# A routed two-layer decoder kernel: token rows looked up by token number instead of copied into expert blocks

## The chip, the core and the metric

The kernel runs on one core of one Trainium2 chip. A core has five engines that run side by side: TensorE (PE in the profile, its weight loads PEld), VectorE (DVE), ScalarE (ACT), GpSimd (POOL) and SyncE (SP), and 16 DMA engines that all queues share. The metric is the device time of one execution in microseconds. Large tensors stand in device memory (HBM); on chip, tiles have 128 partitions.

## What is computed

Two layers of a causal decoder over 256 tokens of width 1024. Layer 0 is attention and a dense SwiGLU; layer 1 is a gated linear recurrence and eight routed experts, of which each token uses two. The change lies in the experts:

```python
def moe_swiglu(h, w_router, w_gate, w_up, w_down):
    t = h.reshape(N, D)                       # N = 256, D = 1024
    logits = (t @ w_router).astype(jnp.float32)
    top_v, top_e = lax.top_k(logits, 2)
    gates = jax.nn.softmax(top_v, axis=-1)
    ...
    # each expert's rows, in blocks of 128:
    # (silu(xb @ w_gate[e]) * (xb @ w_up[e])) @ w_down[e],  1024 -> 3584 -> 1024
    y = yb.reshape(P, D)[dest] * g_sorted[:, None].astype(t.dtype)
    out = jax.ops.segment_sum(y, tok_sorted, num_segments=N)
```

The reference's router, evaluated on its inputs, gives the eight experts 68, 70, 56, 52, 63, 81, 55 and 67 rows, 512 together. The kernel takes them in "places": expert 0 at place 0, then the others by falling count, so places 1 to 7 hold 81, 70, 67, 63, 56, 55 and 52 rows.

## The kernel before

**Weights.** All weights go through one stream of units of 1 MB (128 partitions x 2048 floats x 4 bytes). SP loads a unit into one of seven buffers `raw` (line 387), once the unit seven before it has been split. ACT copies it to `w_hi` in two halves (lines 749 and 754) and DVE writes the remainder `w_lo` (lines 1169 and 1174), in three slots; a slot is free when TensorE has finished the unit that stood in it. TensorE multiplies a unit by both parts of the tokens: three matmuls of 512 columns for each (lines 1808 to 1810), or two for the "small" experts of at most 64 rows, whose two parts lie side by side (lines 1814 and 1815).

**Phases.** An expert has 28 units for gate and up, and 14 for down. Expert 0's gate and up come first (`block_pair(at, ...)` for `at` 0 to 13, two units each). Then seven phases of 42 units follow: down of one expert interleaved with gate and up of the next. The order of places is 0, 5 (small), 1, 2, 6 (small), 3, 7 (small), 4; the last down ends the program. At the end of each gate and up part TensorE transposes the next expert's 128 rows from `xrow` (`row_transposes`, line 2315).

**Rows.** GpSimd prepares the rows, in program order. Early on it writes zeros to the HBM tensor `sent` (16 blocks of 512 KB) and to parts of `done` (lines 507 to 514). After the router it scales the tokens into `U` (line 554), works out each token's two row numbers (561 to 573), multiplies `U` by the norm's gain (578), and scatters `U` twice into `sent`, by four indirect DMAs (583). It then makes the table of turns that tells SP which expert comes when (586 to 600, semaphore `rounds_in`), and some smaller tables (601 to 615). For each phase, `fetch` (624, 625) reads the block of 128 rows from `sent` into `xrow`, by two DMAs of 256 KB; small experts read their 64 rows twice. When ACT has copied an expert's result into `ybuf` (1038), GpSimd stores it to `done`: a large one by one DMA of 512 KB (650, 665, 673, 675), a small one by two of 256 KB, the second of which adds (634, 636). At the end four indirect DMAs read the rows of `done` back for each token (686), and the last expert's result is added by a matmul.

The order is that of the code on each engine; semaphores join the engines. In the listing `free[b]` is the semaphore on which a PSUM bank is given back, `TR` is bank 4.

Of the kernel before, what the change touches and what calls it, by code (L numbers as in the profile page):

```python
# [17 lines left out]
TT = 2  # L18
# [58 lines left out]
OVER_BLOCK = 6  # L77
LAST_BLOCK = FIRST_BLOCK[LAST_PLACE]
# [60 lines left out]
def build(nc, x, positions, g_mix, g_ffn, g_final, w_in_attn, w_out_attn, attn_sinks, w_in_rec,  # L139
# [3 lines left out]
    with ctx:  # L143
# [54 lines left out]
        half_row = sb("half_row", [P, 2, 14], I32)  # L198
        nrounds = sb("nrounds", [P, 2], I32)
# [56 lines left out]
        sent = nc.dram_tensor("sent", [(2 * NE + 1) * CAP, D], F32).ap()  # L256
# [61 lines left out]
        rows_set, rows_sent, row_block = sem("rows_set"), sem("rows_sent"), sem("row_block")  # L318
        tab_set, counted = sem("tab_set"), sem("counted")
# [39 lines left out]
        Y_FREED = (13, 14)  # L359
        ZEROED = 2 * NE - 1 + NE + 1 + NE - SMALL_FROM  # L360
# [94 lines left out]
        def _(pool):  # L455
# [36 lines left out]
            for m in range(2):  # L492
# [4 lines left out]
                for c, (place, small) in enumerate(BEHIND_LOOP):  # L497
# [3 lines left out]
                pool.iota(half_row[:, m, 13:14], pattern=[[0, 1]], base=FIRST_BLOCK[BEHIND_LOOP[1][0]] - 1,  # L501
                          channel_multiplier=0).then_inc(tab_set, 1)
            pool.wait_ge(unit_done, 20)
            pool.memset(zeros, 0.0).then_inc(zero_set, 1)
            pool.wait_ge(zero_set, 1)
# [4 lines left out]
            for q in range(SMALL_FROM, NE):  # L510
                r = FIRST_BLOCK[q] * CAP + HALF
                pool.dma_start(done[r:r + HALF, :], zeros[0:HALF]).then_inc(zeroed, 16)
            pool.wait_ge(zeroed, 16 * ZEROED)
            pool.dma_start(sent[2 * NE * CAP:, :], zeros).then_inc(y_stored, 16)
# [38 lines left out]
            for t in range(TT):  # L553
                pool.tensor_scalar(U[:, t, :], X[:, t, :], ss[:, 3, 4 + t:5 + t], None, ALU.mult).then_inc(u_done, 1)
            pool.wait_ge(counted, 1)
# [19 lines left out]
            pool.wait_ge(gain_row_in, 16)  # L575
            for t in range(TT):
                pool.wait_ge(u_done, TT + t)
                pool.tensor_tensor(U[:, t, :], U[:, t, :], gain_row, ALU.mult).then_inc(u_done, 1)
            pool.wait_ge(u_done, 2 * TT)
            pool.wait_ge(y_stored, 16)  # L580
# [15 lines left out]
            for m in range(2):  # L596
                behind = 2 * FIRST_BLOCK[BEHIND_LOOP[0][0]]
                link(pool.tensor_scalar(half_row[:, m, 0:1], over[:, 0:1], float(2 * OVER_BLOCK + m - behind),
                                        float(behind), ALU.mult, ALU.add))
            pool.tensor_copy(nrounds[:, 1:2], nrounds[:, 0:1]).then_inc(rounds_in, 1)  # L600
            link(pool.tensor_scalar(row_f[:, 1], row_f[:, 0], LAST_BLOCK * CAP - 0.5, None, ALU.is_lt))
# [15 lines left out]
            sent_h = sent.rearrange("(r p) d -> p r d", p=HALF)  # L617
# [3 lines left out]
            def fetch(lower, upper):  # L621

                pool.wait_ge(rows_sent, 16 * 2 * TT)
# [42 lines left out]
            for q in range(4):  # L666
                past = rounds_past + FFN_UNITS * (1 + q)
                if q < 3:
                    pool.wait_ge(unit_done, before * FFN_UNITS + past)
                    fetch(ahead_of[q + 1][0] + 1, ahead_of[q + 1][1] + 1)  # L670
# [1750 lines left out]
```

## Time and profile before

| | us |
|---|---|
| median of three runs | 1438.3 (1437.0 to 1439.32) |
| profiled execution, its own time | 1438.36 |
| its span, first to last instruction | 1436.6 |

| engine | busy us | share of span |
|---|---|---|
| TensorE matmul | 1402.4 | 98% |
| VectorE | 1203.6 | 84% |
| ScalarE | 999.9 | 70% |
| GpSimd | 137.0 | 10% |

The table is of the whole program. The routed experts take the stretch from about 520 us to the end; before it stand attention, the dense layer and the recurrence. The time of the profiled execution lies 1.8 us above its span and within 0.1 us of the median. Matmuls overlap in the records: one of 512 columns is shown with some 390 ns, and the next starts sooner than that.

### The profile page before, as it was taken

Reading aid. Unit: us, or ns where it says so; the run is one execution under the profiler, and the core shown is the slowest. Engines: PE = TensorE matmul, PEld = TensorE weight load, DVE = VectorE, ACT = ScalarE, POOL = GpSimd, SP = SyncE. Lnnn points to the kernel's source line nnn. Section 1 sums busy time; section 2 is a strip of 40 time slices with the busy share of each in tenths; the row PEclk is TensorE's granted clock in tenths of the full one; section 3 lists DMA queues with packets and bytes.
Section 4 is the critical chain, followed back from the end, with each engine's and each line's share of the span. In section 5 each row is a group of like instructions: output and inputs, shape, how many; then the busy total and the mean of one; then the engine's idle time right before and its main releaser. Section 6 shows DMA issues by size and latency. Waiting matters only on the chain.

```text
span 1436.6 us, 19266 instructions
## 1 busy us (share of the span) xinstructions
PE 1402.4 (98%) x6739; PEld 1153.3 (80%) x6739; DVE 1203.6 (84%) x1455; ACT 999.9 (70%) x1245; POOL 137.0 (10%) x187
## 2 busy tenths in 40 slices
PE   8999999999999999999999999999999989999997
PEld 6768888888988888878888788888888768887876
DVE  7776644554897679999989989999989989999898
ACT  7556344444632577788878878788878878888785
POOL 1000400000144058100000000000000000000002
PEclk9999999999999999999999999999999999999999
DMA  9514798555442459999999999999999999999994
GB/s 336 193 60 162 273 412 284 193 176 176 162 162 91 160 184 355 372 413 410 409 398 412 408 385 413 407 391 414 407 392 413 408 386 413 408 412 413 396 416 158
DMA packets 135886, 460.85 MB, mean 321 GB/s; under 512 B 9208, under 2 KB 18480, under 8 KB 121456
## 3 DMA queue, kind: packets, MB, share of 16 engines
q1 hardware_dynamic: 126752, 433.09, 78.4%
q0 software_dynamic: 7168, 25.43, 4.9%
q10 hardware_dynamic: 1872, 1.12, 0.3%
q8 instruction: 54, 0.88, 0.3%
q14 instruction: 40, 0.33, 0.1%
HBM read 438.90 MB, written 20.71 MB: 320 GB/s over the span
## 4 chain that ended last, share of the span: by engine, by line
PE 61%; DMA 14%; DVE 12%; ACT 3%; issue 3%; DVEq 0%; SPq 0%; ACTq 0%
PE bank L1808 17%; PE bank L1810 17%; PE bank L1809 17%; DMA raw<-in_w_gate_moe_dram 5%; DMA raw<-in_w_up_moe_dram 5%; DVE w_lo L1174 5%; DVE w_lo L1169 4%; DMA raw<-in_w_down_moe_dram 4%; PE bank L1814 2%; PE bank L1815 2%; ACT w_hi L749 2%; PE bank L2188 1%; PE bank L2013 1%; ACT w_hi L754 1%; DVE work L1433 1%
## 5 line engine op out<-in xcount | busy, mean ns | idle before, releaser
L749 ACT ACTIVATE w_hi<-raw 128x1024 fp32r<-128x1024 f32 x411 | 436.0, 1061 | 360.4 <-PE bank L1810 264.1
L1169 DVE TENSOR_TENSOR w_lo<-raw,w_hi 128x1024 fp32r<-128x1024 f32 x411 | 506.5, 1232 | 155.3 <-ACT w_hi L749 152.5
L1174 DVE TENSOR_TENSOR w_lo<-raw,w_hi 128x1024 fp32r<-128x1024 f32 x411 | 508.3, 1237 | 0.3 <-ACT w_hi L754 0.3
L1808 PE MATMUL bank<-w_hi,t_hi 128*128 128x512 f32 (+1 forms) x1088 | 431.8, 397 | 5.3 <-DVE w_lo L1169 2.3
L754 ACT ACTIVATE w_hi<-raw 128x1024 fp32r<-128x1024 f32 x411 | 429.7, 1046 | 0.5 <-DMA raw<-in_w_in_attn_dram 0.5
L1809 PE MATMUL bank<-w_lo,t_hi 128*128 128x512 f32 (+1 forms) x1088 | 422.7, 389 | 0.0
L1810 PE MATMUL bank<-w_hi,t_hi 128*128 128x512 f32 x672 | 263.2, 392 | 0.0
L1808 PEld LDWEIGHTS bank<-w_hi,t_hi 128*128 128x128 f32 x1088 | 205.4, 189 | 48.9 <-issue 4.2
L1809 PEld LDWEIGHTS bank<-w_lo,t_hi 128*128 128x128 f32 x1088 | 205.3, 189 | 41.1 <-issue 1.0
L1810 PE MATMUL bank<-w_hi,t_lo 128*128 128x512 f32 (+1 forms) x472 | 182.4, 386 | 0.0
L1808 PE MATMUL bank<-w_hi,h_hi 128*128 128x512 f32 x408 | 163.0, 399 | 3.3 <-DVE w_lo L1169 2.9
L1810 PE MATMUL bank<-w_hi,h_lo 128*128 128x512 f32 x408 | 159.7, 391 | 0.0
L1809 PE MATMUL bank<-w_lo,h_hi 128*128 128x512 f32 x408 | 159.1, 390 | 0.0
L1810 PEld LDWEIGHTS bank<-w_hi,t_hi 128*128 128x128 f32 x672 | 126.7, 189 | 27.5
L1810 PEld LDWEIGHTS bank<-w_hi,t_lo 128*128 128x128 f32 x472 | 88.6, 188 | 18.3
L1808 PEld LDWEIGHTS bank<-w_hi,h_hi 128*128 128x128 f32 x408 | 76.7, 188 | 22.3 <-DVE w_lo L1169 5.2
L1810 PEld LDWEIGHTS bank<-w_hi,h_lo 128*128 128x128 f32 x408 | 76.6, 188 | 16.5
L1809 PEld LDWEIGHTS bank<-w_lo,h_hi 128*128 128x128 f32 x408 | 76.7, 188 | 14.7
L1814 PE MATMUL bank<-w_hi,h_hi 128*128 128x512 f32 x168 | 67.8, 404 | 6.7 <-ACT ST L1054 3.0
L1815 PE MATMUL bank<-w_lo,h_hi 128*128 128x512 f32 x168 | 66.1, 393 | 0.0
L1814 PEld LDWEIGHTS bank<-w_hi,h_hi 128*128 128x128 f32 x168 | 31.5, 188 | 18.9 <-DVE w_lo L1169 7.7
L1814 PE MATMUL bank<-w_hi,t_hi 128*128 128x512 f32 x112 | 43.7, 390 | 0.0
(347 smaller groups left out, 1343.8 us busy)
## 6 DMA issues: line engine op xcount, KB each, us to landing
raw<-in_w_gate_moe_dram SPq DMA_DIRECT2D x112, 1024.0 KB, 13.7
raw<-in_w_up_moe_dram SPq DMA_DIRECT2D x112, 1024.0 KB, 13.6
raw<-in_w_down_moe_dram SPq DMA_DIRECT2D x112, 1024.0 KB, 13.7
raw<-in_w_in_rec_dram SPq DMA_DIRECT2D x16, 1024.0 KB, 5.6
raw<-in_w_gate_dense_dram SPq DMA_DIRECT2D x14, 1024.0 KB, 5.3
raw<-in_w_up_dense_dram SPq DMA_DIRECT2D x14, 1024.0 KB, 5.4
raw<-in_w_down_dense_dram SPq DMA_DIRECT2D x14, 1024.0 KB, 5.0
raw<-in_w_in_attn_dram SPq DMA_DIRECT2D x8, 1024.0 KB, 15.2
```

Of the source, the lines that this page charges most:

```text
L749: act.activation(w_hi[:, (u - 1) % SPL, half], raw[:, r, half], ACT.Copy).then_inc(hi_half, 1)
L754: act.activation(w_hi[:, (u - 1) % SPL, half], raw[:, r, half], ACT.Copy).then_inc(hi_done, 1)
L1169: dve.tensor_tensor(w_lo[:, s, half], raw[:, r, half], w_hi[:, s, half].bitcast(F32), ALU.subtract).then_inc(lo_half, 1)
L1174: dve.tensor_tensor(w_lo[:, s, half], raw[:, r, half], w_hi[:, s, half].bitcast(F32), ALU.subtract).then_inc(lo_done, 1)
L1433: dve.tensor_tensor(hb, hb, bank[up_bank][:], ALU.mult).then_inc(free[up_bank], 1)
L1808: pe.matmul(o, lh, rh, start=start, stop=False)
L1809: pe.matmul(o, lh, rl, start=False, stop=False)
L1810: return pe.matmul(o, ll, rh, start=False, stop=stop)
L1814: pe.matmul(o, packed, rh, start=start, stop=False)
L1815: return pe.matmul(o, packed, rl, start=False, stop=stop)
L2013: last = pe.transpose(bank[b][:, c * P:(c + 1) * P], rows_h[:, c // 2, c % 2, :], ident[:])
L2188: last = pe.matmul(bank[lb][0:keys, c * P // 2:(c + 1) * P // 2].rearrange("p (n h) -> p n h", h=half), kT[:, at:at + keys], qv[:, :, 1, : ...
```

## The change

`sent` is gone. The scaled tokens are written once, in token order, to `tokens_out` (256 rows and one row of zeros). What is scattered by row number is the token's number, one float for each row, into `ids` (2048 entries, first filled with 65536, which stands for "no token"). GpSimd reads `ids` back by block into `by_block` (one DMA for the 16 blocks, six for the small experts' halves), TensorE transposes that (19 columns) at `at == 6` of expert 0, ACT copies the product to `token_f`, and GpSimd makes of it the table `token_at` (for each block a column of 128 token numbers) and `slot_at` (the row of `done` that belongs to each, or a number past its end). `fetch` is now one indirect DMA that gathers rows of `tokens_out`, and large results are stored by one indirect DMA; entries past the bound are skipped in both. `done` is zeroed whole. The gain multiply and the write of the tokens stand ahead of the work on row numbers.

```diff
-            for r in range(1, 2 * NE):
-                pool.dma_start(sent[r * CAP:(r + 1) * CAP, :], zeros).then_inc(zeroed, 16)
-            for r in (*range(OVER_BLOCK, OVER_BLOCK + NE), LAST_BLOCK):
+            pool.dma_start(tokens_out[TOK:, :], zeros[0:1]).then_inc(zeroed, 16)
+            pool.dma_start(ids.rearrange("(r p) o -> r (p o)", p=CAP), empty).then_inc(zeroed, 16)
+            for r in (0, *range(2, BLOCKS)):
                 pool.dma_start(done[r * CAP:(r + 1) * CAP, :], zeros).then_inc(zeroed, 16)
...
+            pool.wait_ge(u_done, 2 * TT)
+            for t in range(TT):
+                pool.dma_start(tokens_out[t * P:(t + 1) * P, :], U[:, t, :]).then_inc(rows_sent, 16)
             pool.wait_ge(counted, 1)
...
-                    pool.indirect_dma_start(out=sent, out_offset=bass.IndirectOffsetOnAxis(ap=row_to[:, t, r:r + 1], axis=0),
-                                            in_=U[:, t, :], in_offset=None).then_inc(rows_sent, 16)
+                    pool.indirect_dma_start(out=ids, out_offset=bass.IndirectOffsetOnAxis(ap=row_to[:, t, r:r + 1], axis=0),
+                                            in_=token_id[:, t:t + 1], in_offset=None).then_inc(ids_sent, 16)
...
             pool.tensor_copy(nrounds[:, 1:2], nrounds[:, 0:1]).then_inc(rounds_in, 1)
+            pool.wait_ge(ids_sent, 16 * 2 * TT)
+            of_block = ids.rearrange("(r p) o -> r (p o)", p=CAP)
+            pool.dma_start(by_block[0:BLOCKS], of_block).then_inc(ids_in, 16)
+            for q in range(SMALL_FROM, NE):
+                r, c = FIRST_BLOCK[q], SMALL_COL + q - SMALL_FROM
+                for half in (slice(0, HALF), slice(HALF, CAP)):
+                    pool.dma_start(by_block[c:c + 1, half], of_block[r:r + 1, 0:HALF]).then_inc(ids_in, 16)
+            pool.memset(xrow, 0.0).then_inc(cleared, 1)
...
+            pool.wait_ge(free[TR], TR_FREED)
+            link(pool.tensor_scalar(slot_f[:], token_f[:, 0:BLOCKS], TOK - 0.5, float(EMPTY), ALU.is_gt, ALU.mult))
+            link(pool.tensor_tensor(slot_f[:], slot_f[:], slot_of[:], ALU.add))
+            pool.tensor_copy(slot_at[:], slot_f[:]).then_inc(slot_set, 1)
...
-                pool.dma_start(xrow[0:HALF], sent_h[:, bass.ds(lower, 1), :]).then_inc(row_block, 16)
-                pool.dma_start(xrow[HALF:CAP], sent_h[:, bass.ds(upper, 1), :]).then_inc(row_block, 16)
+                pool.tensor_tensor(token_now[:], at, unit_of[:], ALU.mult).then_inc(col_set, 1)
+                pool.wait_ge(col_set, times)
+                pool.tensor_tensor(behind_wait[:], unit_of[:], unit_of[:], ALU.mult)
+                pool.indirect_dma_start(out=xrow, out_offset=None, in_=tokens_out,
+                                        in_offset=bass.IndirectOffsetOnAxis(ap=token_now[:, 0:1], axis=0),
+                                        bounds_check=TOK, oob_is_err=False).then_inc(row_block, 16)
...
+                pool.indirect_dma_start(out=done, out_offset=bass.IndirectOffsetOnAxis(ap=slot_now[:, 0:1], axis=0),
+                                        in_=ybuf, in_offset=None, bounds_check=BLOCKS * CAP - 1,
+                                        oob_is_err=False).then_inc(y_stored, 16)
...
+                if w == 1:
+                    wait_full(TR)
+                    act.activation(token_f[:, 0:LAST_COL], bank[TR][:, 0:LAST_COL], ACT.Copy).then_inc(free[TR], 1)
...
             for at in range(2 * FB):
+                if at == 6:
+                    pe.wait_ge(ids_in, 16 * (1 + 2 * (NE - SMALL_FROM)))
+                    open_bank(TR)
+                    pe.transpose(bank[TR][:, 0:LAST_COL], by_block[:], ident[0:LAST_COL, 0:LAST_COL]).then_inc(full[TR], 1)
                 block_pair(at, t_hi, False)
```

How the order moves is shown at three places. First GpSimd, where the row numbers are ready (`row_to`). Before:

```order
L573 CAST row_to<-row_f 128x4 [waits pool_seq]
L578 TENSOR_TENSOR U<-U,work 128x1024 [waits u_done,gain_row_in,rows_set]
L578 TENSOR_TENSOR U<-U,work 128x1024 [waits u_done]
L583 DMA sent<-U,row_to 2176x1024 [waits y_stored,u_done]
L583 DMA sent<-U,row_to 2176x1024 x3
L586 TENSOR_TENSOR work<-work,iota 128x64
```

The same place now:

```order
L603 TENSOR_TENSOR rowf<-rowf 128x2 [waits pool_seq]
L605 COPY row_f<-rowf 128x2 [waits pool_seq]
L606 CAST row_to<-row_f 128x4 [waits pool_seq]
L610 DMA ids<-token_id,row_to 2048x1 [waits rows_set]
L610 DMA ids<-token_id,row_to 2048x1 x3
L613 TENSOR_TENSOR work<-work,iota 128x64
```

The two multiplies of `U` have moved up, ahead of the row numbers, with the two writes of `tokens_out` behind them; the four indirect DMAs now move one float for each row.

Second, GpSimd at the end of the table of turns, where `rounds_in` is given. Before:

```order
L595 TENSOR_SCALAR nrounds<-work 128x1 [waits pool_seq]
L598 TENSOR_SCALAR half_row<-work 128x1 [waits pool_seq] x2
L600 COPY nrounds<-nrounds 128x1 [waits pool_seq]
L601 TENSOR_SCALAR row_f<-row_f 128x4
L602 TENSOR_TENSOR row_f<-row_f 128x4 [waits pool_seq]
```

The same place now:

```order
L622 TENSOR_SCALAR nrounds<-work 128x1 [waits pool_seq]
L624 TENSOR_SCALAR col_of<-work 128x1 [waits pool_seq]
L626 COPY nrounds<-nrounds 128x1 [waits pool_seq]
L629 DMA work<-ids 16x128 [waits ids_sent]
L633 DMA work<-ids 1x16x4 x6
L634 MEMSET work 128x1024
L635 TENSOR_SCALAR row_f<-row_f 128x4
```

One small instruction has gone, and a wait, seven DMAs (into `by_block`) and a clearing of `xrow` have come.

Third, TensorE in expert 0's gate and up, where unit 12 of 28 (counted from 0) begins. Before:

```order
L1808 MATMUL bank<-w_hi,t_hi 128x512
L1809 MATMUL bank<-w_lo,t_hi 128x512
L1810 MATMUL bank<-w_hi,t_hi 128x512
L1808 MATMUL bank<-w_hi,t_hi 128x512 [waits lo_half,free3,free2]
L1809 MATMUL bank<-w_lo,t_hi 128x512
```

The same place now:

```order
L1869 MATMUL bank<-w_hi,t_hi 128x512
L1870 MATMUL bank<-w_lo,t_hi 128x512
L1871 MATMUL bank<-w_hi,t_hi 128x512
L2428 MATMUL bank<-ident,work 128x19 [waits free4,ids_in]
L1869 MATMUL bank<-w_hi,t_hi 128x512 [waits lo_half,free3,free2]
```

A transpose of 19 columns that waits for the seven DMAs (`ids_in`) stands in the row ahead of unit 12's matmuls.

## Rows read from the trace of the kernel before

**Rows 1.** The page: span, and busy time of each engine (share of span, count).

```profile
span 1436.6 us, 19266 instructions
PE 1402.4 (98%) x6739; PEld 1153.3 (80%) x6739; DVE 1203.6 (84%) x1455; ACT 999.9 (70%) x1245; POOL 137.0 (10%) x187
```

**Rows 2.** Windows, TensorE: stretch, length, busy (count), clock, DMA share, GB/s.

```profile
943.90:1051.00 107.10, 106.69 (x486) 1.00 1.02 404
1275.20:1386.70 111.50, 106.50 (x475) 0.98 1.02 409
```

**Rows 3.** Timeline, the first of each phase's row transposes: start us, us, engine, line.

```profile
594.62 1.04 PE L2315 MATMUL bank<-ident,work 128*128 128x128 f32 x8
...
697.44 1.03 PE L2315 MATMUL bank<-ident,work 128*128 128x128 f32 x8
...
810.12 1.03 PE L2315 MATMUL bank<-ident,work 128*128 128x128 f32 x8
...
928.26 1.03 PE L2315 MATMUL bank<-ident,work 128*128 128x128 f32 x8
...
1035.08 1.03 PE L2315 MATMUL bank<-ident,work 128*128 128x128 f32 x8
...
1147.25 1.03 PE L2315 MATMUL bank<-ident,work 128*128 128x128 f32 x8
...
1258.32 1.03 PE L2315 MATMUL bank<-ident,work 128*128 128x128 f32 x8
```

**Rows 4.** Timeline of GpSimd from the router on.

```profile
517.57 5.74 POOL L554 TENSOR_SCALAR U<-X,ss 128x1024 f32<-128x1024 f32 x2 [59.91 <-DVE work L1642]
...
536.39 6.62 POOL L578 TENSOR_TENSOR U<-U,work 128x1024 f32<-128x1024 f32 x2
...
551.75 0.39 POOL L586 TENSOR_TENSOR work<-work,iota 128x64 f32<-128x64 f32 x1
...
562.52 1.07 POOL L600 COPY nrounds<-nrounds 128x1 int32<-128x1 int32 x1
```

**Rows 5.** One GpSimd line: min/median/max ns, first and last start.

```profile
L572 POOL COPY row_f<-rowf x2: 186/705/1224, 529.6 to 534.8; 128x2 f32<-128x2 f32 x2
```

**Rows 6.** Timelines of TensorE, ACT and DVE: first matmul of expert 0, units 13 and 14.

```profile
522.72 0.47 PE L1808 MATMUL bank<-w_hi,t_hi 128*128 128x512 f32 x1 [1.36 <-issue]
...
554.08 1.06 ACT L749 ACTIVATE w_hi<-raw 128x1024 fp32r<-128x1024 f32 x1 [0.71 <-PE bank L1810]
...
556.80 1.06 ACT L749 ACTIVATE w_hi<-raw 128x1024 fp32r<-128x1024 f32 x1 [0.71 <-PE bank L1810]
...
560.06 1.21 DVE L1174 TENSOR_TENSOR w_lo<-raw,w_hi 128x1024 fp32r<-128x1024 f32 x1
```

**Rows 7.** Tile `sent`: landings; line 624 (a fetch): issue, ns, landings; `raw`, 520 to 600.

```profile
DMA to landing us min/median/max: 3.2/9.5/23.8
...
L624 POOL DMA_DIRECT2D work<-sent x7: 509/522/643, 578.3 to 1170.0; - x7
...
DMA to landing us min/median/max: 6.6/8.6/10.0
...
DMA to landing us min/median/max: 5.1/13.0/18.1
```

**Rows 8.** Timeline: GpSimd waits for the first half of a small result to land.

```profile
832.50 0.90 POOL L636 DMA_DIRECT2D done<-work  x1 [6.24 <-DMA done<-work]
```

**Rows 9.** Windows, all engines: after a store and a fetch at 1051, and beyond; 540 to 550.

```profile
1055.00:1065.00 10.00, 10.00 (x46) 8.27 (x45) 7.04 (x7) 5.42 (x7) 0.00 (x0) 1.00 1.03 344
1065.00:1110.00 45.00, 44.69 (x202) 36.56 (x201) 44.17 (x45) 38.52 (x46) 0.00 (x0) 1.00 1.02 413
...
540.00:550.00 10.00, 9.22 (x41) 7.28 (x40) 10.00 (x8) 6.77 (x8) 8.79 (x5) 1.00 0.66 202
```

**Rows 10.** Timeline of TensorE, last phase; window behind that pause (busy, clock, DMA share, GB/s).

```profile
1326.91 0.49 PE L1814 MATMUL bank<-w_hi,h_hi 128*128 128x512 f32 x1 [3.02 <-ACT ST L1054]
...
1328.00:1332.00 4.00, 4.00 (x14) 0.57 1.03 417
```

More of the change, by code:

```diff
@@ L77 @@
 OVER_BLOCK = 6
+BLOCKS = 2 * NE
+SMALL_COL = BLOCKS
+LAST_COL = BLOCKS + NE - SMALL_FROM
+EMPTY = 65536
 LAST_BLOCK = FIRST_BLOCK[LAST_PLACE]
@@ L255, in build @@
         zeros = w_at(9216, D)
-        sent = nc.dram_tensor("sent", [(2 * NE + 1) * CAP, D], F32).ap()
+        by_block = work[0:LAST_COL, 12288:12288 + CAP]
+        empty = work[0:BLOCKS, 10240:10240 + CAP]
+        tokens_out = nc.dram_tensor("tokens_out", [TOK + 1, D], F32).ap()
+        ids = nc.dram_tensor("ids", [BLOCKS * CAP, 1], F32).ap()
         done = nc.dram_tensor("done", [2 * NE * CAP, D], F32).ap()
@@ L595, in _ @@
             link(pool.tensor_scalar(nrounds[:, 0:1], over[:, 0:1], float(NE), 1.0, ALU.mult, ALU.add))
[L596 to L599, printed above, removed]
+            behind = SMALL_COL + BEHIND_LOOP[0][0] - SMALL_FROM
+            link(pool.tensor_scalar(col_of[:, 0:1], over[:, 0:1], float(OVER_BLOCK - behind), float(behind), ALU.mult,
+                                    ALU.add))
             pool.tensor_copy(nrounds[:, 1:2], nrounds[:, 0:1]).then_inc(rounds_in, 1)
+            pool.wait_ge(ids_sent, 16 * 2 * TT)
[6 more added lines that the diff above has]
+            pool.memset(xrow, 0.0).then_inc(cleared, 1)
             link(pool.tensor_scalar(row_f[:, 1], row_f[:, 0], LAST_BLOCK * CAP - 0.5, None, ALU.is_lt))
@@ new lines, in _, with fetch @@
+            pool.wait_ge(rows_sent, 16 * TT)
+            pool.wait_ge(cleared, 1)
+            pool.wait_ge(slot_set, 1)
+            def fetch(col, times):
+                at = token_at[:, col:col + 1] if isinstance(col, int) else token_at[:, bass.ds(col, 1)]
+                pool.tensor_tensor(token_now[:], at, unit_of[:], ALU.mult).then_inc(col_set, 1)
[4 more added lines that the diff above has]
+                                        bounds_check=TOK, oob_is_err=False).then_inc(row_block, 16)
@@ L669, in _ @@
                     pool.wait_ge(unit_done, before * FFN_UNITS + past)
-                    fetch(ahead_of[q + 1][0] + 1, ahead_of[q + 1][1] + 1)
+                    place, small = BEHIND_LOOP[q + 1]
+                    fetch(SMALL_COL + place - SMALL_FROM if small else LAST_COL if place == LAST_PLACE else FIRST_BLOCK[place],
+                          before + (4 + q))
                 results_ready(before + (2 + q))
                 if q == 0:
-                    pool.dma_start(done_v[:, bass.ds(before + FIRST_BLOCK[LOOP_PLACE - 1], 1), :], ybuf).then_inc(y_stored, 16)
+                    store_large(before + FIRST_BLOCK[LOOP_PLACE - 1], before + 2)
                 elif q == 2:
-                    pool.dma_start(done_v[:, bass.ds(ahead_of_third + 1, 1), :], ybuf).then_inc(y_stored, 16)
+                    store_large(FIRST_BLOCK[BEHIND_LOOP[1][0]], before + 3)
                 else:
@@ L2371, in _ @@
             with pe.Fori(0, before) as i:
-                n.enter(i, {k: c for k, c in dict(ROUND, row=32).items() if k[:4] != "full"})
+                n.enter(i, {k: c for k, c in dict(ROUND, row=16).items() if k[:4] != "full"})
                 phase(False, False, t_hi)
```

86 lines of the change are left out of this document (52 added, 34 removed).

## The prediction

> **What bounds the kernel now.** I read the page first: TensorE is busy 98% of the span, VectorE 84% [rows 1]. That alone would say that transfers cost nothing. The windows say more: all 16 DMA engines are also busy in the experts, at 404 to 409 GB/s [rows 2]. So two bounds lie close together, and the next view must tell which holds in which phase. The first row transpose of each phase is a clock tick of the program [rows 3]. The distances between ticks are 102.8, 112.7, 118.1, 106.8, 112.2 and 111.1 us. The first covers only 40 units, and 118.1 is the phase with two large experts, which has 56 more matmuls. The other four phases have the same matmuls, and yet one takes 106.8 us and three take 111 to 113. In the window of the short one TensorE is busy 106.69 of 107.10 us [rows 2]: that is TensorE's own pace. The three long ones wait for weights, by 5.9, 5.4 and 4.3 us, 15.6 together. In the last phase TensorE is idle 5.0 of 111.5 us [rows 2], of which 3.0 is a wait for ACT that has nothing to do with weights [rows 10]; 2.0 remain. The experts thus hold about **17.6 us** in which TensorE waits for transfers. That is what fewer bytes can give back, and also what can absorb a delay of TensorE.
>
> Why the transfers lose time shows behind a store and a fetch: for 10 us the rate is 344 GB/s, and 413 once only weights move [rows 9]. A pair of 1.05 MB thus costs its bytes, 2.5 us, and (413 - 344)/413 x 10 = 1.7 us more.
>
> **The change, part by part.** *Bytes of the fetches.* Before, seven fetches of 0.524 MB, 3.67 MB. Now a row of 4 KB moves for each valid entry: small experts read theirs twice, 2 x (56 + 55 + 52) = 326 rows; places 1 to 3 have 81 + 70 + 67 = 218; place 4 reads all 128, as its empty entries point to the row of zeros. 672 rows are 2.75 MB: 0.92 MB less. *Bytes of the large stores.* Before 4 x 0.524 = 2.10 MB; now 68 + 81 + 70 + 67 = 286 rows, 1.17 MB: 0.93 MB less. Together 1.84 MB, at 413 GB/s [rows 9] **4.5 us**. The slow-down of 1.7 us for each of six pairs is 10 us; with half the rows it may halve (5 us) or stay (0). The middle is 2.5.
>
> *The scatter.* 2.1 MB to `sent` go out behind 543 us, where transfers begin to be the bound (from 540 to 550 their share is still 0.66 [rows 9]). They take 2.1/0.413 = 5.1 us of transfer time. The 1.05 MB of `tokens_out` go out near 531, ahead of that, where a delay is covered by weights already loaded: nothing. If that cover were gone it would be 2.5 us. *The zeroing* lies in the dense layer, far from any wait for weights: nothing, either way.
>
> *The new wait.* TensorE may not begin unit 12 of expert 0 before `ids_in`. Where is it then? It starts expert 0 at 522.7 and ACT takes up a new unit each 2.72 us as TensorE frees a slot; the split that starts at 556.80 had waited for unit 11's slot [rows 6]. So TensorE comes to unit 12 at about **556.4**. GpSimd's way to `ids_in`, from durations of the same instructions [rows 4]:
> scaling ends at 517.57 + 5.74 = 523.3; the gain multiply, moved up, 6.6 more, 530.0; two DMAs at 0.52 [rows 7] and a hand-over of 0.3, 531.4; the row numbers took 536.39 - 523.31 = 13.1, so 544.5; four indirect DMAs took 551.75 - 543.01 = 8.7, taken over unchanged, 553.2; the table of turns took 562.52 + 1.07 - 551.75 = 11.8, less one instruction of 1.07, 564.0. The last of these instructions fall into the pause, when VectorE has run out of work (its last split ends at 561.3 [rows 6]). The same small copy on GpSimd took 1.22 and 0.19 us [rows 5]; I take two of them at the short time, which gives 562.0. Then seven DMAs at 0.52, 565.7. The last one's landing is the unknown. The bounds are 3.2 and 10.0 us [rows 7]; a store of 256 KB was awaited 6.24 us [rows 8], and without its own bytes (about 1 us at half the rate) some 5.5 from the issue remain, which I take. `ids_in` comes at 565.2 + 5.5 = 570.7: TensorE stands **14.3 us**, with 12 to 19 as bounds. Queued behind it are all matmuls; ACT waits for the transpose too (`wait_full(TR)`), and so VectorE's splits and SP's loads, which wait for them. After a pause of 3.0 us the granted clock fell from 2.4 to 1.2 GHz, and stood at 0.57 over 4 us, which lost 1.7 us [rows 10]. I add that: **16.0 us** on TensorE.
>
> The price of so small a DMA is also in the Trainium skill, page "DMA: Bandwidth & Descriptors", section "Anatomy of one DMA — SWDGE (gpsimd) path": about 2.0 us fixed, plus the bytes. By it `ids_in` would come 3.5 us sooner and the pause would be 10.8; this trace shows no DMA from GpSimd that landed in less than 3.2 us.
>
> *The same pause on the transfers.* They are not idle at once. The load of unit 21 goes out when unit 14 is split, 561.3 [rows 6], and lands 13.0 us later [rows 7], at 574.3 before; without the scatter's 5.1 us, at 569.2. The load of unit 22 needs unit 15 split, whose slot comes free when unit 12 is done: 570.7, 0.3 for the transpose, 4.4 for twelve matmuls at the lower clock, 3.5 for the split, 578.7. So the weights are behind by 578.7 - 574.3 = **4.4 us**, about a quarter of TensorE's delay; a few units follow at TensorE's 2.72 us, 1 us more.
>
> *The first fetch* now needs `token_at`: GpSimd reaches it some 5 small instructions after its tables, about 590, and it lands by 600. The transposes that need it stand at 594.6 + 16 = 610.6: covered by 10 us, and without that cover each us late would add to the pause. *Later fetches and stores* have some 90 us until they are needed: their two extra instructions and the longer issue are hidden. *The last small store and the read back* at the end are unchanged.
>
> **The sum**, against the profiled execution (1438.36; 0.1 us above the median). Two lines run to the end, and the later one counts. TensorE: + 16.0 - 17.6 = -1.6 us. Transfers: + 4.4 + 1.0 - 4.5 - 2.5 = -1.6 us (from +0.9 to -4.1 with the slow-down's bounds). Both end in the same place: 1438.3 - 1.7, about **1436.6 us**.
>
> **The rivals.**
> *The delay is fully repaid and more.* The ids land after 3.2 us and the indirect DMAs of single floats are cheaper to issue. The pause is then 10 to 12 us, TensorE's line is -4 to -6, the transfers' -4 to -6 with the slow-down halved. For it: VectorE stands still while GpSimd works, as in the short copy [rows 5]. Against it: other landings take 6.6 to 10.0. Time 1433.
> *Slower: the round trip of the row numbers.* Its place is the wait for `ids_in`. With 8.6 to 10 us for the last landing, as a fetch takes [rows 7], or a scatter of floats that holds up the read behind it, `ids_in` comes at 574 to 577, and TensorE's line is + 4 to + 6. It decides from about 573.5 on, that is a pause of 17 us, beyond which the 17.6 us of waits no longer repay pause and clock; and if VectorE, at nearly the weights' pace itself, cannot follow a TensorE that catches up, several us less are repaid. Time 1443.
> *The change does not do what it says.* If a skipped entry still costs its place in the transfer, no bytes are saved: transfers + 5.4, time 1443.7. For it: the instruction still names 128 rows. Against it: nothing in this trace, which has no skipped entries.
>
> **How the numbers follow.** A measurement of this kernel can tell about 0.2%, 2.9 us, from no change. The forecast has a chance of 0.38 and a range of its own from 1434 to 1440: 0.28 of it is "the same", 0.08 faster, 0.02 slower. The first rival has 0.27, of which 0.26 is faster and 0.01 the same (its near end). The second has 0.27: 0.22 slower, 0.05 the same. The third has 0.08, all slower. That gives faster 0.34, same 0.34, slower 0.32. The range from 1430.5 to 1446 takes in the bounds of the landing and of the slow-down, and leaves out the far ends of both sides.
>
> **What would show it.** In the changed profile: a gap on TensorE ahead of a transpose of 19 columns, near 556 us, of 12 to 19 us, and the clock at its lower level behind it; the first row transposes near 611 instead of 594.6; then distances of about 107 us in all mixed phases, so that the tick at 1258.3 comes at the same time as before; GpSimd's queue with about 1.8 MB less in fetches and stores and no `sent`. The prediction is wrong if the gap is shorter than 10 us or longer than 20, if phases of 111 us remain after the pause, or if the rate behind a store and a fetch does not recover.

## The result, and the profile after

The changed kernel takes 1446.0 us, median of 5 runs (1444.3 to 1446.8), beside 1438.2 us (1437.0 to 1439.3) for the kernel before: ratio 1.0053, 95% interval 1.0038 to 1.0068. It is slower by 7.8 us; the forecast was 1436.6, in a range up to 1446, and 1446.03 lies just past its end. The profiled execution has a span of 1444.8 us, 8.2 more than before, and the accounts below are made with spans.

The first lines of the page and its row of GpSimd's DMA queue (packets, MB, share of 16 engines):

```profile
span 1444.8 us, 19264 instructions
PE 1399.2 (97%) x6740; PEld 1154.4 (80%) x6740; DVE 1203.2 (83%) x1455; ACT 996.8 (69%) x1246; POOL 154.8 (11%) x210
...
q0 software_dynamic: 5648, 17.06, 3.3%
```

TensorE's busy time is 3 us less than in [rows 1], in a span 8 us longer. Its waits from 540 us on, by line (us in total, times, longest), name the new one:

```profile
PE bank L2428 <- DMA work<-ids: 18.1, 1, 18.1
...
PE bank L1869 <- DVE w_lo L1228: 1.7, 5, 0.6
...
PE bank L1875 <- DVE w_lo L1228: 1.6, 2, 0.8
```

The timeline of TensorE around it (start us, us, engine, line; idle time before it in brackets):

```profile
574.86 0.29 PE L2428 MATMUL bank<-ident,work 19*128 19x19 f32 x1 [18.07 <-DMA work<-ids]
...
577.38 0.63 PE L1871 MATMUL bank<-w_hi,t_hi 128*128 128x512 f32 x1
...
578.99 0.40 PE L1870 MATMUL bank<-w_lo,t_hi 128*128 128x512 f32 x1
```

TensorE stands 18.1 us, and the matmuls behind the pause take 0.63 us until 578, and then 0.39 to 0.40: the clock had gone to the lower of its two levels, 1.2 for 2.4 GHz (granted 0.50, in the windows below). GpSimd's timeline shows what was late:

```profile
530.94 0.84 POOL L594 TENSOR_TENSOR rowf<-cols,work 128x16 f32<-128x16 f32 x1
...
536.46 1.08 POOL L599 TENSOR_TENSOR rowf<-rowf 128x16 f32<-128x16 f32 x1
...
549.81 1.12 POOL L610 DMA_INDIRECT ids<-token_id,row_to  x1 [0.30 <-POOL row_to L606]
...
555.21 0.96 POOL L610 DMA_INDIRECT ids<-token_id,row_to  x1 [0.30 <-issue]
...
561.80 0.19 POOL L626 COPY nrounds<-nrounds 128x1 int32<-128x1 int32 x1
566.92 0.59 POOL L629 DMA_DIRECT2D work<-ids  x1 [4.93 <-DMA ids<-token_id,row_to]
567.51 2.92 POOL L633 DMA_DIRECT2D work<-ids  x6
```

The row numbers took 18.6 us (530.94 to 549.5), because nearly every small instruction took 1.08 us. GpSimd had its tables done at 562.0, exactly as forecast, and then waited 4.93 us for the scatter of single floats, which landed some 11 us after the last of its four issues. The last read of the list landed 4.9 us after it was issued (569.9 to 574.9). The windows over the pause (stretch, length, busy time and count of PE, PEld, DVE, ACT and POOL, granted clock, DMA share, GB/s) show what became of the transfers:

```profile
550.00:555.00 5.00, 5.00 (x23) 4.14 (x23) 5.00 (x6) 3.58 (x4) 4.29 (x3) 1.00 1.03 410
555.00:560.00 5.00, 1.79 (x8) 1.14 (x7) 4.75 (x5) 4.15 (x6) 4.54 (x5) 1.00 1.06 226
560.00:565.00 5.00, 0.00 (x0) 0.00 (x0) 0.36 (x1) 0.00 (x0) 1.56 (x7) 0.63 1.11 201
565.00:570.00 5.00, 0.00 (x0) 0.00 (x0) 0.00 (x0) 0.00 (x0) 3.08 (x7) 0.50 0.82 283
570.00:575.00 5.00, 0.14 (x1) 0.14 (x1) 0.00 (x0) 0.00 (x0) 3.48 (x10) 0.50 0.86 343
575.00:580.00 5.00, 5.00 (x16) 3.97 (x17) 0.00 (x0) 0.47 (x2) 3.39 (x12) 0.67 0.01 4
580.00:585.00 5.00, 5.00 (x24) 4.13 (x23) 3.81 (x4) 3.73 (x4) 0.87 (x1) 1.00 0.42 111
585.00:590.00 5.00, 5.00 (x24) 4.14 (x23) 4.28 (x4) 4.02 (x4) 0.00 (x0) 1.00 0.98 371
```

Two different losses stand here. From 555 to 570 the DMA engines are busy (share 0.82 to 1.11) and deliver half: that is the scatter. From 575 to 585 they have next to nothing to do: ACT and VectorE stand still with TensorE (their columns), and SP can load no further unit until they have split one. The ticks of [rows 3], the first row transposes, carry the delay through the program. The first and the last of them:

```profile
614.84 1.03 PE L2376 MATMUL bank<-ident,work 128*128 128x128 f32 x8
...
1266.76 1.03 PE L2376 MATMUL bank<-ident,work 128*128 128x128 f32 x8
```

The ticks between are the bounds of the windows below. Against [rows 3] the delay is 20.2 us at the first tick, 18.9 at 716, 16.3 at 826, 15.4 at 1050 and 8.4 at the last. So this kernel gains some 12 us on the kernel before on the way. TensorE's windows from tick to tick (stretch, length, busy and count, clock, DMA share, GB/s) tell where:

```profile
716.36:826.42 110.06, 110.06 (x502) 1.00 1.02 410
...
943.61:1050.43 106.82, 106.42 (x485) 1.00 1.01 400
1050.43:1160.44 110.01, 110.01 (x501) 1.00 1.02 411
1160.44:1266.76 106.32, 104.70 (x469) 1.00 1.03 409
```

In two of them TensorE is busy to the last 10 ns, and they hold 501 and 502 matmul records where the short one holds 485. The mixed phases of 110 us are not short ones with waits in them; they are longer work. The kernel before has the same counts:

```profile
697.44:810.12 112.68, 111.70 (x501) 1.00 1.02 406
...
1147.25:1258.32 111.07, 106.49 (x469) 0.98 1.03 403
```

The code says why they differ. A phase with one small expert has 56 matmuls fewer than one with two large experts, as the prediction has it. But the tick comes while four units of that phase's down part are still to follow (`LAG`), so a stretch from tick to tick takes four down units from the phase ahead of it. A small down unit has four matmuls fewer than a large one. From 697 us on the five stretches thus lack 40, 16, 56, 40 and 72 matmuls of the 542 (526 + 16) that a stretch of large units alone would have, and the records show 501, 526, 486, 501 and 469.

### The profile page after: what moved, and what is told of

Its sections match the earlier page's. It is cut to its first block, busy times and chain, and to the rows that moved or that the text cites. A ratio compares the mean times of both kernels' runs of the same rounds, so it can differ in the third digit from the quotient of the medians.

```text
span 1444.8 us, 19264 instructions
## 1 busy us (share of the span) xinstructions
PE 1399.2 (97%) x6740; PEld 1154.4 (80%) x6740; DVE 1203.2 (83%) x1455; ACT 996.8 (69%) x1246; POOL 154.8 (11%) x210
## 3 DMA queue, kind: packets, MB, share of 16 engines
q0 software_dynamic: 5648, 17.06, 3.3%
## 4 chain that ended last, share of the span: by engine, by line
PE 73%; DVE 8%; DMA 6%; issue 3%; POOL 3%; ACT 2%; DVEq 0%; SPq 0%; ACTq 0%; POOLq 0%
PE bank L1869 20%; PE bank L1871 20%; PE bank L1870 20%; DMA raw<-in_w_gate_moe_dram 4%; DVE w_lo L1233 3%; PE bank L1875 3%; DVE w_lo L1228 3%; PE bank L1876 3%; PE bank L2074 1%; PE bank L2249 1%; DMA raw<-in_w_down_moe_dram 1%; DMA ids<-token_id,row_to 1%; ACT w_hi L804 1%; PE bank L1890 1%; ACT w_hi L809 0%
## 5 line engine op out<-in xcount | busy, mean ns | idle before, releaser
L1869 PEld LDWEIGHTS bank<-w_hi,h_hi 128*128 128x128 f32 x408 | 76.7, 188 | 20.7 <-DVE w_lo L1228 4.3
L678 POOL TENSOR_TENSOR slot_now<-slot_at,unit_of 128x1 uint32<-128x1 uint32 x4 | 5.0, 1259 | 413.2 <-ACT work L1093 413.2
```

What stands on the lines that cost most here:

```text
L1869: pe.matmul(o, lh, rh, start=start, stop=False)
```

## The experiments

Each group of kernels ran beside the kernel before on the same chip (its medians are 1438.2 to 1438.5). The first question was what the pause costs, the second what the scatter of floats costs, and the third where the gain of the other phases came from.

**The transpose later.** Unit 20 in place of unit 12, and the copies of ACT and the place of VectorE with it:

```diff
-                if w == 1:          # ACT's copy, and likewise VectorE's
+                if w == 2:
-                if at == 6:         # TensorE's transpose
+                if at == 10:
```

> The changed kernel with the transpose of the token numbers (and ACT's copy of it) moved from unit 12 of expert 0 to unit 20. Theory A (the wait for the numbers makes the whole loss, and the bytes saved are worth about 10 us): the gap of 18 us on TensorE goes; GpSimd now has to make its tables beside a working VectorE, so the first fetch may land 5 to 8 us late for its transposes; 1429 to 1435 us. Theory B (the bytes saved are worth little, and the scatter of single floats holds up the weights): 1438 to 1443.

It took 1432.3 us, ratio 0.9959 (0.9949 to 0.9970), as theory A said. The 18.1 us are gone, and a wait for the first fetch has come in their place:

```profile
PE bank L2376 <- DMA work<-tokens_out,token_now: 4.7, 1, 4.7
```

**The transpose at unit 18, the first fetch ahead of the tables.** With `at == 9`, and the tables that nobody needs yet (`row_from`, `gates`, `SL`, `gl`) moved behind the fetch on GpSimd:

```diff
-            link(pool.tensor_scalar(row_f[:, 1], row_f[:, 0], LAST_BLOCK * CAP - 0.5, ...
-            ... (the tables, down to the last gl)
             fetch(SMALL_COL + BEFORE_LOOP[1][0] - SMALL_FROM, 1)
+            link(pool.tensor_scalar(row_f[:, 1], row_f[:, 0], LAST_BLOCK * CAP - 0.5, ...
+            ... (the tables, down to the last gl)
```

> The changed kernel with the transpose at unit 18, and with GpSimd's tables of gates, of the last expert and of the read back moved behind the first fetch. Theory A: neither a gap at the transpose nor one at the first row transposes, each under 2 us: 1427 to 1431. Theory B: 1438 to 1443, as in the first run.

1429.7 us, ratio 0.9940 (0.9924 to 0.9957), span 1427.8, and no wait of TensorE for ids or fetch. The wait for `ids_in` is thus worth 16.3 us of the changed kernel's 1446.0; without it the change gains 8.6 us.

**The pause alone, in the kernel before.**

```diff
             for at in range(2 * FB):
+                if at == 6:
+                    pe.wait_ge(last_done, TT + 1)
                 block_pair(at, t_hi, False)
```

> The kernel before with one wait added: TensorE may not begin unit 12 of expert 0 until GpSimd has finished its tables (about 570 to 573), a gap of 14 to 17 us with no saving of bytes and no scatter of floats. Theory A (TensorE's delay is what counts, some 9 us of it are regained in phases that waited for weights): 1438 + 16 + 1.7 - 9 = 1446 to 1447. Theory B (the end is set by the transfers, which stand still for only 4 to 5 us of the gap): 1442 to 1443.

1446.7 us, ratio 1.0061 (1.0044 to 1.0077). That is theory A's time, but by luck: the gap was shorter than it had taken, 10.8 us and not 14 to 17, and less was regained than its 9 us:

```profile
PE bank L1808 <- POOL gl L615: 10.8, 1, 10.8
```

A gap of 10.8 us cost 8.4 us (8.7 by the spans) in a kernel that was thought to hold 17.6 us with which to repay it. The first tick is 13.3 us late against [rows 3], the one at 937 us 8.4, and the last 8.9. TensorE's windows from tick to tick show where it stopped being repaid:

```profile
709.47:819.49 110.02, 110.02 (x501) 1.00 1.03 405
...
1043.55:1156.24 112.69, 111.89 (x502) 1.00 1.02 404
1156.24:1267.19 110.95, 106.46 (x470) 0.98 1.03 404
```

The first of these took 112.7 us in the kernel before; its wait is gone. The last two took 112.2 and 111.1 there, and take as long here. So the waits in the stretches next behind the pause repay some of it (4.9 us), and the later ones repay nothing. A likely reason, not shown, is that the pause lets the weight buffers fill, which covers the next slow-downs, and that each later slow-down comes upon the same buffers as before.

**The scatter of floats alone, in the kernel before.** `ids` as in the change, 512 entries, and nobody reads it:

```diff
+            for t in range(TT):
+                for r in range(2):
+                    pool.indirect_dma_start(out=ids, out_offset=bass.IndirectOffsetOnAxis(ap=row_to[:, t, r:r + 1], axis=0),
+                                            in_=token_id[:, t:t + 1], in_offset=None).then_inc(ids_sent, 16)
```

> The kernel before, with the scatter of 512 single floats to HBM added behind the scatter of the rows; nobody waits for it. Theory A (its price is only its own landing): 1438 to 1439. Theory B (small writes hold up the weight packets beside them, as the rate of 27 to 280 GB/s between 557 and 567 us in the changed kernel suggests): the packets slow down here too, and 2 to 5 us are lost, 1440 to 1443.

1444.3 us, ratio 1.0047 (1.0030 to 1.0064): 2 KB that nobody waits for cost 6 us, more than either theory had given them. Windows of TensorE (busy and count, clock, DMA share, GB/s):

```profile
555.00:560.00 5.00, 5.00 (x23) 1.00 1.03 420
560.00:565.00 5.00, 5.00 (x23) 1.00 1.20 205
565.00:570.00 5.00, 5.00 (x23) 1.00 0.74 199
```

For 10 us the loads run at half their rate. (420 - 202) GB/s x 10 us = 2.2 MB of weights are missing behind that, 5.3 us at 413 GB/s.

**The same scatter with entries of 64 bytes.**

```diff
-        token_id = sb("token_id", [P, TT])
+        token_id = sb("token_id", [P, TT, 16])
-        ids = nc.dram_tensor("ids", [2 * NE * CAP, 1], F32).ap()
+        ids = nc.dram_tensor("ids", [2 * NE * CAP, 16], F32).ap()
```

> The kernel before with the same 512-entry scatter as the last experiment, but each entry 64 bytes wide instead of 4 (the value stands 16 times in its row). Theory A (a write of 4 bytes is what is dear, and it holds up the weight packets beside it): with 64 bytes the stretch from 560 to 570 us moves 350 GB/s or more, and the time is 1439 to 1441. Theory B (what is dear is the number of entries, 512 of them beside saturated queues, at any width): the rate is again near 200 GB/s and the time 1443 to 1446.

1437.8 us, ratio 1.0001 (0.9991 to 1.0010). The same number of entries, to the same places, with 16 times the bytes, costs nothing:

```profile
555.00:560.00 5.00, 5.00 (x23) 1.00 1.03 419
560.00:565.00 5.00, 5.00 (x23) 1.00 1.03 420
565.00:570.00 5.00, 5.00 (x24) 1.00 1.03 414
```

So it is the width of 4 bytes that holds up the loads, not the number of entries (theory A). The Trainium skill, page "DMA: Bandwidth & Descriptors", section "Why small descriptors are slow (HBM only)", puts the price of small descriptors down to some 3 cycles for each packet and 32 bytes of descriptor for each operation. An estimate from that has 512 entries cost much the same at 4 bytes as at 64, and next to nothing at either. These two runs differ by 6.5 us, so for scattered writes of 4 bytes the measurement decides.

**64 bytes in the changed kernel**, the list read back as wide:

> The changed kernel with rows of 64 bytes in ids (the list is also read back 16 times as wide, 0.15 MB). Theory A: the scatter lands in 5 to 7 us instead of 11.6, ids_in comes 4 to 5 us sooner, TensorE's gap ahead of the transpose is 12 to 14 us instead of 18.1, the first fetch is issued sooner, and the time is 1439 to 1442. Theory B: gap 17 to 19 us, time 1445 to 1448.

1443.1 us, ratio 1.0038 (1.0023 to 1.0052), span 1441.1. The gap is a little above what theory A gave it, the time 1 us above:

```profile
PE bank L2428 <- DMA work<-ids: 14.6, 1, 14.6
```

GpSimd no longer waits for the scatter. That is 3.5 us of the 18.1, and 14.6 is within 0.3 us of the forecast's 14.3, which had taken the scatter as landed by then.

**64 bytes and the transpose at unit 18.**

> The version with the transpose at unit 18 and the fetch ahead of the tables, with rows of 64 bytes in ids. Theory A: the rate from 555 to 570 us is 350 GB/s or more instead of 181 to 257, some 2.5 MB or 5 us of weights are won back, and the time is 1424 to 1427. Theory B: 1429 to 1431, as with 4 bytes.

1426.4 us, ratio 0.9920 (0.9903 to 0.9936), span 1425.5: the fastest of all, 12.1 us below the kernel before and 19.6 below the changed one. From 565 to 570 the rate fell to 330 GB/s, below what theory A gave, while the list was read back; in the two windows ahead it was 412 and 411. Its ticks are the changed kernel's without the delay:

```profile
696.64 1.03 PE L2377 MATMUL bank<-ident,work 128*128 128x128 f32 x8
...
1247.49 1.04 PE L2377 MATMUL bank<-ident,work 128*128 128x128 f32 x8
```

716.36 - 696.64 = 19.7 us, and 1266.76 - 1247.49 = 19.3 us, 550 us later: next to nothing of the delay is repaid. The versions of the changed kernel, as "gap, and span above 1425.5", are: 0 and 0 (this one), 0 and 2.3 (4-byte entries), 4.7 and 6.3 (transpose at unit 20), 8.0 and 9.8 (below, with `sent`), 14.6 and 15.6 (64 bytes), 18.1 and 19.3 (the changed kernel). Where there is a gap it comes back whole, and with it 1 to 2 us, of which the clock probably explains the most.

**All 128 rows moved each time.** Empty entries read the row of zeros, and large stores write all their rows, so that no entry is skipped; this is built on the version at unit 18 with 4-byte entries (1429.7 us):

```diff
-            link(pool.tensor_scalar(slot_f[:], token_f[:, 0:BLOCKS], TOK - 0.5, float(EMPTY), ALU.is_gt, ALU.mult))
+            link(pool.tensor_scalar(slot_f[:], token_f[:, 0:BLOCKS], TOK - 0.5, 0.0, ALU.is_gt, ALU.mult))
+            link(pool.tensor_scalar(token_f[:], token_f[:], float(TOK), None, ALU.min))
```

> The version with the transpose at unit 18, where every gather reads all 128 rows (an empty entry reads the row of zeros) and every large store writes all 128: no entry is skipped any more, the instructions are the same but for one small one. Theory A (the transfers are the bound behind 600 us, and a skipped entry moves nothing): the 1.84 MB come back at 410 GB/s, 4.5 us, and with them up to 2.5 us of slow-down: 1434 to 1437. Theory B (a skipped entry costs its place in the transfer anyway, or TensorE is the bound): 1429 to 1431.

1430.6 us, ratio 0.9951 (0.9934 to 0.9967), and the same span of 1427.8. Theory A falls. The bytes did move again:

```profile
q0 software_dynamic: 5648, 18.90, 3.6%
```

18.90 MB and not 17.06, in as many packets (5648). So a skipped entry keeps its packet, and moves no row. The bytes are worth 0.9 us there by the medians, less than the two intervals can tell apart (1429.7 had 0.9924 to 0.9957). Fewer bytes can't be what made the phases shorter.

**The form of the transfers put back**, on top of the last kernel: each fetch two plain DMAs of 64 rows, each large store one. The fetches read rows 0 to 127 of `tokens_out` for every expert, so this kernel, and the next one built on it, leaves out the choice of rows; the work is the same.

```diff
-                pool.indirect_dma_start(out=xrow, out_offset=None, in_=tokens_out,
-                                        in_offset=bass.IndirectOffsetOnAxis(ap=token_now[:, 0:1], axis=0),
-                                        bounds_check=TOK, oob_is_err=False).then_inc(row_block, 16)
+                pool.dma_start(xrow[0:HALF], tokens_out[0:HALF, :]).then_inc(row_block, 16)
+                pool.dma_start(xrow[HALF:CAP], tokens_out[HALF:CAP, :]).then_inc(row_block, 16)
...
-                pool.indirect_dma_start(out=done, out_offset=bass.IndirectOffsetOnAxis(ap=slot_now[:, 0:1], axis=0),
-                                        in_=ybuf, in_offset=None, bounds_check=BLOCKS * CAP - 1,
-                                        oob_is_err=False).then_inc(y_stored, 16)
+                pool.dma_start(done_v[:, col, :] if isinstance(col, int) else done_v[:, bass.ds(col, 1), :],
+                               ybuf).then_inc(y_stored, 16)
```

> The last experiment's kernel (all 128 rows moved each time) with the form of its large transfers put back: each fetch is two plain DMAs of 64 rows each, each large store one plain DMA, as in the kernel before, with the small instructions ahead of them kept. The rows fetched are simply rows 0 to 127 of tokens_out and not the expert's own, so the results differ; the work is the same. Theory A (the indirect form, not fewer bytes, is what took the slow-down behind a store and a fetch away): the 10 us behind each such pair move near 340 to 350 GB/s again, TensorE waits for weights in most phases, and the time is 1434 to 1438. Theory B (the form is nothing, the gain lay in the scatter of 2.1 MB to sent that is gone): no such stretch, 1430 to 1432.

1441.0 us, ratio 1.0020 (1.0009 to 1.0031), 10.4 us above the kernel that it is built on, with as many bytes in these transfers, and above even theory A's range. The windows behind the store and the fetch near 1060 us:

```profile
1060.00:1065.00 5.00, 5.00 (x23) 1.00 1.02 422
1065.00:1070.00 5.00, 5.00 (x23) 1.00 1.03 304
```

**Plain, but never two at once**: a fetch waits until the store ahead of it has landed.

```diff
+                if not isinstance(times, int) or times > 1:
+                    pool.wait_ge(y_stored, 16 * times - 16)
```

> As the kernel of the experiment with plain DMAs, but each fetch waits until the large store or small store issued before it has landed, so that the two never run together; in the indirect version the issue of the store takes GpSimd 5.2 us, and so the fetch went out 7 us behind it too. Theory A1 (it is reading and writing at once that slows the transfers): the slow-down is gone, 1430 to 1432. Theory A2 (plain DMAs from GpSimd slow the loads whatever stands beside them): about the same as the run without the wait, within 1.5 us, with the slow stretches in two parts.

1441.6 us, ratio 1.0025 (1.0015 to 1.0035), the same as without the wait (theory A2). But the slow stretch is not in two parts. The store was issued at 1056.3 us and the fetch at 1066.1, and only the fetch has one behind it:

```profile
1060.00:1065.00 5.00, 5.00 (x24) 1.00 1.00 415
1065.00:1070.00 5.00, 5.00 (x24) 1.00 1.03 417
1070.00:1075.00 5.00, 5.00 (x24) 1.00 1.03 282
1075.00:1080.00 5.00, 5.00 (x26) 1.00 1.02 398
```

It isn't reading and writing at once. It is the fetch: in this run the other two pairs of a large store and a fetch have 391 to 426 GB/s behind the store, and 289 and 271 behind the fetch. The kernel before says the same where one of the two stands alone, a fetch at 578.3 us and a large store at 1275.2:

```profile
580.00:585.00 5.00, 5.00 (x24) 1.00 1.06 328
...
1280.00:1285.00 5.00, 5.00 (x23) 1.00 1.03 424
```

**The scatter to `sent` put back** into the fastest version, behind that of `ids`; nobody reads it.

> The version with the transpose at unit 18 and rows of 64 bytes (1426.4 us), with the scatter of 2.1 MB of token rows to a tensor of its own put back behind the scatter of ids; nobody reads it. Theory A (TensorE is the bound behind 600 us in this version, with the loads ahead of it): most of the 5.1 us of transfer time is absorbed, 1427 to 1430. Theory B (transfers are the bound to the end): 1431 to 1433.

1437.4 us, ratio 0.9996 (0.9986 to 1.0005), above both theories. The reason is one that neither had: its issues stand ahead of the reads of the list in GpSimd's order, and TensorE waited for the list again.

```profile
PE bank L2436 <- DMA work<-ids: 8.0, 1, 8.0
```

Of the 9.8 us of span that were added, 8.0 are that gap and some 1 to 2 the clock behind it, as in the list above. Nothing is left for the 2.1 MB. The run was meant for the bytes and shows the order, so what they cost by themselves rests on the next run.

**The form alone, in the kernel before.** The seven fetches from `sent` and the four large stores go by indirect DMAs with a fixed table of row numbers, all 128 rows each time. `sent` is scattered as before; there is no `ids`, no transpose of it, no pause. Shown is the fetch; the large stores go the same way:

```diff
-                pool.dma_start(xrow[0:HALF], sent_h[:, bass.ds(lower, 1), :]).then_inc(row_block, 16)
-                pool.dma_start(xrow[HALF:CAP], sent_h[:, bass.ds(upper, 1), :]).then_inc(row_block, 16)
+                pool.indirect_dma_start(out=xrow, out_offset=None, in_=sent,
+                                        in_offset=bass.IndirectOffsetOnAxis(ap=row_now[:, 0:1], axis=0),
+                                        bounds_check=(2 * NE + 1) * CAP - 1, oob_is_err=False).then_inc(row_block, 16)
```

> The kernel before, with one part of the change alone: its seven fetches from sent and its four large stores go by indirect DMAs, with row numbers from a fixed table, all 128 rows each time. Token rows are still scattered to sent (2.1 MB), there is no ids, no transpose of it and no pause; as many bytes move as before. Theory A (the form of these transfers is what slowed the loads, and without that TensorE is the bound at its own pace, which the versions without a pause reached at 1426 to 1428): 1427 to 1431. Theory B (form and bytes of the fetches and stores are of no account, the gain of the other versions came from the scatter to sent that is gone): 1436 to 1439.

1427.3 us (1425.7 to 1429.0, 5 runs), ratio 0.9920 (0.9906 to 0.9933). That is 10.9 us for one part of the change, with no byte saved: GpSimd's queue moves 25.96 MB, 0.5 more than before, since one more block of `sent` is zeroed early on. Page, and windows over the same store and fetch as [rows 9]:

```profile
q0 software_dynamic: 7200, 25.96, 4.7%
```

```profile
1055.00:1060.00 5.00, 5.00 (x24) 1.00 1.03 417
1060.00:1065.00 5.00, 5.00 (x24) 1.00 1.01 412
```

Where [rows 9] has 344 GB/s, these have 417 and 412, and behind the lone first fetch, where the kernel before has 328, there are now 387:

```profile
580.00:585.00 5.00, 5.00 (x24) 1.00 1.05 387
```

The slow-down is gone, not halved. One rival is left. The new form of a fetch is also one DMA of 128 rows in place of two of 64, and no run has one plain DMA of 128 rows, so whether "indirect" or "whole" is what counts is not shown.

## Why the prediction was wrong, step by step

The sum on TensorE's line was + 16.0 - 17.6 = -1.6 us; measured is + 19.3 - 11.1 = + 8.2 us. Here 19.3 is the span above the version without a pause (1444.8 - 1425.5), and 11.1 is what that version gains on the kernel before (1436.6 - 1425.5). Both terms were mis-sized, and the second also has another cause than the prediction gave it: the 11.1 us are not waits that a delay repays, but waits that the new form of the transfers took away.

- **The 17.6 us that TensorE could win back: wrong, and the largest miss (6.5 us).** The step said that four phases have the same matmuls, so that the one of 106.8 us is TensorE's own pace and the others hold 4.3 to 5.9 us of waits. The phases do, but the stretches between the ticks do not: they hold 501, 486, 501 and 469 matmul records. In the fastest version they take 110.0, 106.8, 110.0 and 106.8 us. What the kernel before held against that is 2.6, 0, 2.2 and 4.3 us, 0.9 in the stretch with two large experts and 1.3 in the first. A window over each stretch of the kernel before would have shown the counts, and a comparison of times without them was the fault. The floor is a measured one: four versions with a gap of 0.5 us or none, one of them built on the kernel before, lie at spans of 1425.5 to 1427.8.
- **That waits far behind a delay absorb it: wrong as well.** The run with the pause alone shows it. By the prediction's rule, and with the right 11.1 us in it, a first tick 13.3 us late would have left some 2 us at the end. 8.7 were left, as only 4.9 us were repaid and the last two stretches kept their waits. The transfers' line gave even the longer pause only 5.4. The changed kernel repays next to nothing: its waits for split weights are 3.3 us with the pause and without it.
- **The pause: mechanism and place right, 3.8 us too short.** 18.1 us for 14.3, inside the stated 12 to 19. GpSimd came to its reads at 562.0 as forecast, by two errors that cancelled (row numbers 18.6 us for 13.1; the scatter's issues 6.7 for 8.7 and the table of turns 5.8 for 8.8). What was missing was the wait for the scatter to land, which the sum had at nothing and which took 4.9 us; the reads' own landing was 0.6 us shorter than the 5.5 taken. With 64-byte entries the wait was gone and the gap was 14.6.
- **The clock behind the pause: right.** The tick at 716 is 19.7 us late beside the fastest version, for a gap of 18.1; 1.6 us for the forecast's 1.7. Most of it is seen directly, in the 0.63 us matmuls from 575 to 578.
- **The price of a small DMA by the Trainium skill.** About 2.0 us fixed (page "DMA: Bandwidth & Descriptors", section "Anatomy of one DMA — SWDGE (gpsimd) path") would by estimate have given a pause of 10.8. The last read landed 4.9 us after it was issued, beside busy DMA engines (share 0.86), so the trace does not agree; the 5.5 taken from a store's landing was nearer.
- **The transfers' line: its price for the pause was off, and without effect.** It gave the pause a cost of 5.4 us. The windows show some 7 us of it lost to the scatter's half rate (555 to 575) and 9 more to full buffers (575 to 590). But behind 590 TensorE waits only 3.3 us for split weights, as in the version without a pause: the loads caught up, so this line did not set the end.
- **The slow-down behind a store and a fetch: seen, and its cause missed.** It was given a value from 0 to 5 us, in proportion to bytes. It stands behind the plain fetches of two halves, not behind the large stores, and goes to zero with the new form, whatever the bytes (10.9 us in the kernel before, 10.4 on the way back). The saved bytes themselves were forecast right (1.84 MB; 18.90 - 17.06), but worth 0.9 us or nothing in the version in which they were tried. What they would be worth in the kernel before, with plain transfers, was not tried.
- **Hidden steps: right.** The first fetch landed in time, the longer issues on GpSimd (5.2 us for a large store) held up nobody, and TensorE begins expert 0 at 523.0 us for 522.7, so the zeroing moved next to nothing. The cover of the first fetch is not wide: with the transpose at unit 20 it was gone, and cost 4.7 us.
- **The rivals.** What happened is the second one by its place and price (a scatter that holds up the read, a pause beyond 17 us). Its turning point was wrong: with 11.1 us gained, it decides from a gap of some 9.5 us on and not from 17. The third, that no bytes are saved because skipped entries cost their place, is refuted: the queue moved 17.06 MB against 18.90 with all rows moved. The packet of such an entry does stay, but moving all the rows changed the time by 0.9 us at most.

## What to carry to other kernels

When a delay is to be repaid by waits elsewhere, count the instructions of each stretch before two stretches are compared by their times: an unequal count looks just like a wait. Nor is every later wait there to repay: a pause put into the kernel before got back only what the next stretches held. Beside a stream of loads that runs at full rate, the form of a side transfer can matter more than its bytes: here fetches by two plain DMAs and stores by one cost the kernel 10.9 us over single indirect ones of the same rows, and scattered single floats cost 6 us where entries of 64 bytes cost none. A list that makes a round trip through HBM belongs as late as its first reader allows. Of this change the form of the transfers was a gain of 11 us and the wait for the list, with its scatter of floats, a loss of 19, and only runs with one part at a time told them apart.

## What was not expected of the hardware

- 512 scattered writes of 4 bytes held a stream of weight loads at 199 and 205 GB/s for two windows of 5 us (420 before them), with the DMA share at 1.20 and 0.74; at 64 bytes the same windows have 420 and 414. In the changed kernel such a scatter landed some 11 us after the last issue.
- A fetch by two plain DMAs from GpSimd, 0.5 MB together, slowed all transfers together to 265 to 346 GB/s in the slowest window of 5 us behind it; a large plain store that stood by itself left them at 391 to 426, and indirect DMAs of the same rows at 406 to 424 near 1060 us. Why is not settled. It is not the bytes, and not reading beside writing; whether it is the plain form or the two halves of 64 rows was not tried.
- Small instructions on GpSimd mostly took about 1.08 us while VectorE was working through its splits, and about 0.2 once it stood still. The same copy that ends the table of turns took 1.07 us at 562.5 in the kernel before ([rows 4]) and 0.19 at 561.8 in the changed one, where VectorE was idle from 560.4 on.
